# Two token blocks of a mixed Mamba, latent-attention and differential-attention network: the low half of the weight split from two engines to one, and a constant distance table

## The diff under test

From unit `("ssm_out", 2)`, the 23rd of 134, VectorE makes both halves of wlo, one after the other, and GpSimd none. The distance table holds `-sqrt(32) * distance` and serves all heads; the slope moves into the queries, which ScalarE multiplies by 2**(head + 1) as it copies them out of PSUM, and into the factor of VectorE's reduction. The per-head tables on GpSimd, their two buffers and their semaphore are gone.

```diff
@@ -110,6 +110,8 @@
 X_USES = score_bank_uses()
 X_USE = {use: n for n, use in enumerate(X_USES)}
 
+
+WHOLE_FROM = ("ssm_out", 2)
 
 UNITS = unit_plan()
 NU = len(UNITS)
@@ -174,7 +176,8 @@
 
 TAB, TAB_W = {}, 0
 for _name, _w in (("ident", P), ("tri", P), ("mask3", 3 * P), ("causal", 3 * P), ("dist", T * S),
-                  ("cos_s", T * S), ("sin_s", T * S), ("cos_c", P), ("nsin_c", P), ("inv", HR)):
+                  ("cos_s", T * S), ("sin_s", T * S), ("cos_c", P), ("nsin_c", P), ("inv", HR),
+                  ("q_scale", 4)):
     TAB[_name] = (TAB_W, TAB_W + _w)
     TAB_W += _w
 
@@ -320,7 +323,6 @@
         dsr = arena[:, 9216:10240].rearrange("p (r t k) -> p r t k", r=2, t=T)
         od = arena[:, 10240:11264].rearrange("p (t c) -> p t c", t=T)
         osq = arena[:, 11264:11776]
-        dbias = arena[:, 11776:12800].rearrange("p (r c) -> p r c", r=2)
         sgr = arena[:, 0:1024].rearrange("p (r t c) -> p r t c", r=2, t=T)
         hfr = arena[:, 1024:2048].rearrange("p (r t c) -> p r t c", r=2, t=T)
         xsum = arena[:, 2048:4096].rearrange("p (t c) -> p t c", t=T)
@@ -370,7 +372,6 @@
         ds_psum, ds_max, dp_done, da_done = sem("ds_psum"), sem("ds_max"), sem("dp_done"), sem("da_done")
         do_psum, do_ss, do_rs, do_done = sem("do_psum"), sem("do_ss"), sem("do_rs"), sem("do_done")
         lam_exp = sem("lam_exp")
-        bias_done = sem("bias_done")
         lam_pre = sem("lam_pre")
         lam_done = sem("lam_done")
         ln_mv, ln_rs, ln_done = sem("ln_mv"), sem("ln_rs"), sem("ln_done")
@@ -1466,9 +1467,14 @@
                 def qk_out(i):
 
                     made(act, ("qk", l, i))
-                    act.copy(qkt[:, 2 * i:2 * i + 2, :],
-                             G[QK_ORDER.index(i) % 2].rearrange("p (k c) -> p k c", k=2)
-                             ).then_inc(qk_done, 1)
+                    bank = G[QK_ORDER.index(i) % 2]
+                    if i < 2:
+                        for j in range(2):
+                            ins = act.activation(qkt[:, 2 * i + j, :], bank[:, j * S:(j + 1) * S], ACT.Identity,
+                                                 scale=const("q_scale")[:, 2 * i + j:2 * i + j + 1])
+                    else:
+                        ins = act.copy(qkt[:, 2 * i:2 * i + 2, :], bank.rearrange("p (k c) -> p k c", k=2))
+                    ins.then_inc(qk_done, 1)
 
                 split.until(("qk", l, 0))
                 qk_out(0)
@@ -1571,6 +1577,12 @@
                 c = slice(0, UW // 2)
                 dve.tensor_tensor(wlo[:, u % SPL, c], raw[:, u % RAW, c],
                                   whi[:, u % SPL, c].bitcast(F32), ALU.subtract).then_inc(w_lo_v, 1)
+                if u >= UNIT[WHOLE_FROM]:
+                    if u == UNIT[WHOLE_FROM]:
+                        dve.wait_ge(w_lo_p, u)
+                    c = slice(UW // 2, UW)
+                    dve.tensor_tensor(wlo[:, u % SPL, c], raw[:, u % RAW, c],
+                                      whi[:, u % SPL, c].bitcast(F32), ALU.subtract).then_inc(w_lo_p, 1)
 
             split = Splitter(dve, split_one)
 
@@ -2047,12 +2059,11 @@
                     if n >= 2:
                         dve.wait_ge(dp_done, 2 * NH * l + n - 1)
                     h = n // 2
-                    dve.wait_ge(bias_done, NH * l + h + 1)
                     for t in range(T):
 
                         ins = dve.tensor_tensor_reduce(
                             dsr[:, n % 2, t, :], X[n % 2][:, t * S:(t + 1) * S],
-                            dbias[:, h % 2, t * S:(t + 1) * S], -dscale, BIG, ALU.add, ALU.min,
+                            const("dist")[:, t * S:(t + 1) * S], -dscale * 2.0 ** -(h + 1), BIG, ALU.add, ALU.min,
                             nmax[:, 2 * (n % 2) + t:2 * (n % 2) + t + 1])
                     ins.then_inc(ds_max, 1)
 
@@ -2145,6 +2156,8 @@
 
             def split_one(u):
 
+                if u >= UNIT[WHOLE_FROM]:
+                    return
                 pool.wait_ge(w_hi, u + 1)
                 c = slice(UW // 2, UW)
                 pool.tensor_tensor(wlo[:, u % SPL, c], raw[:, u % RAW, c],
@@ -2224,37 +2237,20 @@
             root(N_Y + 2, GW)
             split.until(("z", 7))
             root(N_Y + 3, GW)
-            split.until(("ssm_out", 7))
+            split.until(WHOLE_FROM, -1)
             root(N_H, D)
-            split.until(("ckv", 0))
             root(N_CKV, KV_LORA)
-            split.until(("cq", 1))
             root(N_CQ, Q_LORA)
-            split.until(("mla_out", 3))
             root(N_F, D)
             root_ln(0)
             for l in range(DEPTH):
-                split.until(("qk", l, 1))
-                for h in range(NH):
-
-                    if h >= 2:
-                        pool.wait_ge(ds_max, 2 * (NH * l + h - 1))
-                    pool.tensor_scalar(dbias[:, h % 2, :], const("dist"),
-                                       -2.0 ** (-8.0 * (h + 1) / NH) * HD ** 0.5, None, ALU.mult
-                                       ).then_inc(bias_done, 1)
-
-                    if h - 2 in D_SPLITS:
-                        split.until((D_SPLITS[h - 2][0], l, D_SPLITS[h - 2][1]))
-                split.until(("w_o", l, 2))
                 for t in range(T):
                     pool.wait_ge(do_ss, T * l + t + 1)
                     a = oss[:, NH * t:NH * t + NH]
                     link(pool.tensor_scalar(a, a, 1.0 / VD, LN_EPS, ALU.mult, ALU.add))
                     pool.tensor_tensor(ors[:, NH * t:NH * t + NH], a, neghalf[:, 0:NH], ALU.pow
                                        ).then_inc(do_rs, 1)
-                split.until(("w_o", l, 1))
                 root_ln(1 + 2 * l)
-                split.until(("down", l, FF_UNITS - 1))
                 root_ln(2 + 2 * l)
 
 
@@ -2281,7 +2277,8 @@
     neg = np.where(i[:, None] >= i[None, :], 0.0, NEG).astype(np.float32)
     put("causal", np.concatenate([np.zeros((P, P), np.float32), neg, neg], 1))
     k = np.arange(S)
-    put("dist", np.concatenate([np.abs(t * P + i[:, None] - k[None, :]) for t in range(T)], 1))
+    put("dist", np.concatenate([-HD ** 0.5 * np.abs(t * P + i[:, None] - k[None, :]) for t in range(T)], 1))
+    put("q_scale", 2.0 ** (2 * np.arange(4)[None, :] + 1 + i[:, None] // (2 * HD)))
     w = 2 * np.pi * np.outer(k, k) / S
     for name, f in (("cos_s", np.cos), ("sin_s", np.sin)):
         m = (f(w) / np.sqrt(S)).astype(np.float32)
```

## The program it belongs to

```python
def diff_attention(q, k, v, lam, lam_init, subln_g):        # q, k: (B, 256, 8 heads, 2, 32)
    slopes = jnp.exp2(-8.0 * jnp.arange(1, N_HEADS + 1) / N_HEADS)     # 2**-(h+1)
    scale = HEAD_DIM ** -0.5
    s = jnp.einsum('bqhcd,bkhcd->bhcqk', qi, k) * scale
    dist = jnp.abs(qpos[:, None] - kpos[None, :])
    s = s - slopes[:, None, None, None] * dist
    p = jax.nn.softmax(s, axis=-1)
    a = p[:, :, 0] - lam * p[:, :, 1]
    o = jnp.einsum('bhqk,bkhd->bqhd', a, v)
    ...
def second_block(...):
    h = layer_norm(x, ln_in_g, ln_in_b)
    for l in range(2):
        ...                     # q, k, v, u = h @ w_in; a = diff_attention; f = fourier_mix(u)
        h = layer_norm(ALPHA * h + concat(a, f) @ w_o, ...)
        h = layer_norm(ALPHA * h + (silu(h @ w_g) * (h @ w_up)) @ w_down, ...)
```

## Where the time went without the edit

| | |
|---|---|
| median of three runs | 1054.21 us (1048.5 to 1057.42) |
| profiled execution | 1048.13 us, span 1046.3 us |
| busy: TensorE / VectorE / ScalarE / GpSimd | 980.0 / 527.5 / 475.9 / 520.0 us |
| GpSimd's half of wlo, L2150 | 134 times, mean 3176 ns, 425.3 us |
| VectorE's half of wlo, L1572 | 134 times, mean 1391 ns, 186.4 us |
| whi on ScalarE, L1151 | 134 times, mean 1910 ns |
| first bias table of a layer on GpSimd, L2242 | 1.51 and 1.50 us in the chain |
| TensorE's waits for the gated product, L470 on L2126 | 7.8 us, 4 times |
| granted clock of TensorE, mean | 0.99 |

### Its profile

The page is one execution under the profiler, slowest core; times in us unless marked ns, Lnnn a source line. Parts: engine busy times, 40 slices in busy tenths (PEclk is TensorE's granted clock), DMA queues, the critical chain, the costliest instruction groups (busy, mean ns, idle before and its releaser), DMA issues.

```text
span 1046.3 us, 13636 instructions
## 1 busy us (share of the span) xinstructions
PE 980.0 (94%) x5086; PEld 798.3 (76%) x5086; DVE 527.5 (50%) x915; ACT 475.9 (45%) x748; POOL 520.0 (50%) x240
## 2 busy tenths in 40 slices
PE   9989899998989898999989999998998989999995
PEld 6989678786878776877668888886876767888884
DVE  4887787644574646375632223236375442232234
ACT  5565545544565642574243434342474334343340
POOL 5433873473523244552635565563752445655652
PEclk9999999999999999999999999999999999999998
DMA  9554212363342243431344454554422324555520
GB/s 370 192 172 151 106 56 84 118 237 126 121 149 94 81 161 127 155 121 41 122 173 178 171 201 174 194 196 161 161 82 81 121 86 156 201 174 194 195 81 40
DMA packets 21803, 151.77 MB, mean 145 GB/s; under 512 B 2544, under 2 KB 2928, under 8 KB 3824
## 3 DMA queue, kind: packets, MB, share of 16 engines
q1 hardware_dynamic: 19872, 142.62, 38.3%
q10 hardware_dynamic: 1872, 8.34, 2.1%
HBM read 149.90 MB, written 1.05 MB: 144 GB/s over the span
## 4 chain that ended last, share of the span: by engine, by line
PE 76%; DVE 11%; ACT 6%; issue 3%; POOL 2%; DMA 1%; SPq 0%; POOLq 0%; DVEq 0%; ACTq 0%
PE ps L470 15%; PE ps L476 15%; PE ps L472 15%; PE ps L1000 3%; ACT whi L1151 3%; PE ps L494 2%; PE ps L496 2%; PE ps L498 2%; PE ps L514 2%; DVE wlo L1572 2%; PE ps L532 2%; PE ps L628 1%; PE ps L1017 1%; DVE res L1997 1%; DVE small L1986 1%
## 5 line engine op out<-in xcount | busy, mean ns | idle before, releaser
L2150 POOL TENSOR_TENSOR wlo<-raw,whi 128x1024 fp32r<-128x1024 f32 x134 | 425.3, 3176 | 411.2 <-ACT whi L1151 411.2
L1151 ACT CAST whi<-raw 128x2048 fp32r<-128x2048 f32 x134 | 255.7, 1910 | 189.9 <-PE ps L476 163.4
L1572 DVE TENSOR_TENSOR wlo<-raw,whi 128x1024 fp32r<-128x1024 f32 x134 | 186.4, 1391 | 277.6 <-ACT whi L1151 277.2
L470 PE MATMUL ps<-whi,ahi 128*128 128x512 f32 (+1 forms) x416 | 162.2, 390 | 7.8 <-DVE arena L2126 7.8
L472 PE MATMUL ps<-wlo,ahi 128*128 128x512 f32 (+1 forms) x416 | 161.1, 387 | 0.0
L476 PE MATMUL ps<-whi,alo 128*128 128x512 f32 (+1 forms) x416 | 156.0, 387 | 0.0
L470 PE MATMUL ps<-whi,bhi 128*128 128x512 f32 (+1 forms) x302 | 118.7, 393 | 3.5 <-issue 2.7
L472 PE MATMUL ps<-wlo,bhi 128*128 128x512 f32 (+1 forms) x302 | 116.1, 384 | 0.0
L470 PEld LDWEIGHTS ps<-whi,ahi 128*128 128x128 f32 x416 | 78.1, 188 | 24.9 <-DVE arena L2126 9.1
L476 PE MATMUL ps<-whi,blo 128*128 128x512 f32 (+1 forms) x302 | 93.2, 384 | 0.0
L476 PEld LDWEIGHTS ps<-whi,alo 128*128 128x128 f32 x416 | 78.1, 188 | 15.8
(11 more groups left out here) (276 smaller groups left out, 1653.3 us busy)
## 6 DMA issues: line engine op xcount, KB each, us to landing
raw<-in_wstream SPq DMA_DIRECT2D x134, 1024.0 KB, 4.8
par<-in_params ACTq DMA_DIRECT2D x5, 1024.0 KB, 5.2
tab<-in_tables ACTq DMA_DIRECT2D x1, 1352.0 KB, 9.0
res<-in_x SPq DMA_DIRECT2D x2, 512.0 KB, 4.6
out<-res SPq DMA_DIRECT2D x2, 512.0 KB, 2.6
wfs<-in_wf ACTq DMA_DIRECT2D x1, 512.0 KB, 9.8
par<-in_params ACTq DMA_DIRECT2D x1, 512.0 KB, 12.2
arena<-in_wsmall ACTq DMA_DIRECT2D x1, 256.0 KB, 8.6
```

Source lines behind the costliest of these rows:

```text
L470: pe.matmul(banks[t][b][:, 0:cw], h_, wh[:, i, c], start=st, stop=False, skip_group_check=True)
L1151: act.copy(whi[:, u % SPL, :], raw[:, u % RAW, :]).then_inc(w_hi, 1)
L1572: dve.tensor_tensor(wlo[:, u % SPL, c], raw[:, u % RAW, c], whi[:, u % SPL, c].bitcast(F32), ALU.subtract).then_inc(w_lo_v, 1)
L2150: pool.tensor_tensor(wlo[:, u % SPL, c], raw[:, u % RAW, c], whi[:, u % SPL, c].bitcast(F32), ALU.subtract).then_inc(w_lo_p, 1)
```

## Measured

The kernel now needs 0.81% more time.

The changed kernel takes 1060.05 us (median of 20 executions, 1055.53 to 1065.80) where the kernel before takes 1050.66 us (20 executions, 1046.65 to 1057.72). The ratio is 1.0081 with a 95% interval of 1.0062 to 1.0101, so it is slower by about 9 us.

A forecast was written before the change was run, and what follows sets the result against it. The prediction took TensorE to bound the kernel and summed +1.6 - 2 + 1.6 + 1 - 2 to about nothing, so 1054 us, between 1045 and 1062, with 0.76 for within 1% and 0.10 for slower by over 1%.

The forecast's parts named there:

- That TensorE bounds the kernel, and that the splits are hidden in the long feed-forward stretches: Whole kernel: TensorE busy 980.0 of 1046.3 us; in long feed-forward stretches the moved halves bring nothing by themselves.
- The norms: Layer norms: 1.2 us behind before the residual sum at three, 0.5 us ahead between token tiles at four; 1.6 us slower.
- The starts of the two attentions: Wait for the first scores: VectorE's second half ends some 2.5 us earlier than GpSimd's half and bias table; 2 us back.
- A split ahead of the feed-forward's start: Split in front of the first feed-forward product: costs about 0.8 us, twice.
- Four more halves inside each attention: Inside each attention: four more VectorE halves cost perhaps 0.5 us a layer, +1 us in the sum.
- The latent attention: Latent attention: may give back 1 to 3 us where GpSimd was late, -2 us in the sum.
- The slow side that the prediction named: Norms, feed-forward starts, attention heads: VectorE's queue shows the extra 1.23 us, centring stays slow; 12 us more, 1066 us.

## Afterwards

### Why the prediction was right and wrong

**The main cause.** The change made TensorE's single waits longer, and after long waits TensorE's granted clock fell from 2.4 to 1.2 GHz more often. Nearly all of the loss is products at half clock. In the two profiles TensorE runs the same 5086 products and is idle 66.3 and 66.2 us; its busy time grew by 9.4 us and the span by 9.3. With the products matched one by one, the 90 that ran at half clock only in the changed kernel made it 11.9 us later, the 22 that did so in both 0.6 us; the 12 that did so only in the kernel before gave 1.8 us back, and the other 4961 gave 1.4 us back. Single waits of over 2 us between products went from 3 to 10 with this change.

Over all executions with a recorded clock its mean was 0.987 before and 0.978 after. It has two levels, so twice the missing share times the span is the time at half clock:

| kernel | executions | mean time, us | mean time at half clock, us |
|---|---|---|---|
| before | 23 | 1050.8 | 26.6 |
| changed | 20 | 1060.0 | 46.0 |
| changed, four long waits filled with unread products | 7 | 1057.5 | 36.5 |
| changed, all long waits filled | 10 | 1051.8 | 23.5 |
| before, the same four waits filled | 10 | 1050.9 | 24.8 |
| changed in the second block only | 5 | 1057.2 | 38.4 |
| constant table alone, GpSimd splits as before | 10 | 1050.2 | 31.0 |

In the profiles 11 to 12 us of half clock lie behind the last product, where TensorE has no work left and nothing is lost. In the 13 executions of the kernel before that ran beside the one with all long waits filled, the two means are 1052.0 and 28.8 us. The 31.0 us with the constant table alone lie inside the scatter of the kernel before (16.7 to 40.1 us).

Among the executions of one kernel the time follows the time at half clock, by a straight-line fit, with 0.40 us per us (before, correlation 0.97) and 0.52 us per us (changed, 0.91). The 19.4 us between the two kernels are then worth 7.8 to 10.1 us, and 9.3 were measured. The Trainium skill, "TensorE: Matmul & The Clock Gate", Terms, puts the penalty at about the throttled time times the missing share of the clock, which is one half here; the two slopes lie near it.

The test by intervention agrees too. With unread products in the long waits, and every split left on VectorE, the changed kernel took 1050.81 us, ratio 0.9995 (0.9967 to 1.0023) to the kernel before. The same kind of products in four waits of the kernel before brought nothing (ratio 1.0014, 0.9991 to 1.0037), so it is not the products as such.

Point by point:

- **That TensorE bounds the kernel, and that the splits are hidden in the long feed-forward stretches: right.** From the start to the end of the first feed-forward's long part the changed kernel went from 6.9 to 6.7 us late, with VectorE doing both halves.
- **The norms, forecast at +1.6 us: the prices right, one place missed.** VectorE was to lose 1.2 us to a second half ahead of the residual sum at three of the four norms, and to come out 0.5 us ahead between the two token tiles at all four, as the centring of the second tile would no longer be stretched. The extra halves cost 1.2 us each, and the centring went from 3.07 to 1.27 us. The three later norms cost some 0.8 us each in TensorE's order (4.0 to 4.8 us late at the first of them, 6.7 to 7.6 and 6.6 to 7.4 at the others), where 1.2 - 0.5 = 0.7 was forecast; TensorE's turning of the second tile there stands behind 12 products on the first tile, which comes later by both extra halves. The first norm cost 0.5 us (4.4 to 4.9) where 0.5 was to come back. A split stands ahead of its residual sum too, as VectorE's timeline before shows:

```profile
383.00 1.23 DVE L1572 TENSOR_TENSOR wlo<-raw,whi 128x1024 fp32r<-128x1024 f32 x1 [4.21 <-ACT whi L1151]
384.14 1.28 DVE L1846 SCALAR_TENSOR_TENSOR res<-res,ps 128x512 f32<-128x512 f32 x2
```

With that place the forecast's own prices give 4 x 0.7 = 2.8 us, and about 3 came. On the stretch: the operation reads two tensors of SBUF beside GpSimd's split, began at 519.91, 0.4 us behind that split, and ended 1.1 us after the split's end at 521.89. The Trainium skill, "SBUF — State Buffer", section "SBUF: two separate sides", says that such an operation and one of GpSimd that reads SBUF share a port pair, which the one that starts first holds for its whole instruction while the other waits; the trace agrees.
- **The starts of the two attentions, forecast at -2 us: right in size, the cause only half.** The changed kernel gained 1.1 us at each. The prediction gave it to VectorE's earlier second half as well as to the missing tables on GpSimd; with the constant table alone, and GpSimd splitting as before, the same 1.1 us came.
- **A split ahead of the feed-forward's start, forecast at +0.8 us twice: the wait right, the rest missing.** TensorE's wait for the gated product grew from 1.82 to 2.39 us, 0.6 us. But behind it products started 0.42 us apart instead of 0.23 until 544.9, and within three microseconds another 1.6 us were lost; the same in layer 1.
- **Four more halves inside each attention, forecast at +1 us: too much.** The lateness moved by 0.2 us in each.
- **The latent attention, forecast at -2 us: the gain came, and more than it was lost.** At its start the kernel before waited 1.84 us and then ran at half clock for 3.4 us; the changed kernel did neither, and went from 1.7 us late at 288 us to 1.9 us early at 304. Then it lost 4.4 us, from 340 to 354, at half clock behind a wait of 2.13 us that had been 0.99 us. With the change in the second block alone this place also had a clock of 0.92, though GpSimd still made its halves there, so no single profile prices it.

**The step that failed** is the sum: it added and took off waits, and took the pace of TensorE's products as fixed, although the chain is three quarters TensorE. The sum of waits by itself was nearly right: idle time did not change. The term that was left out is the clock, worth about +9 us. The forecast of about no change was wrong. That the measured +0.81% still lies within 1%, and 1060.05 us between 1045 and 1062, is owed to their width and not to the working; the 1054 us that it started from were also 3.5 us above the 1050.66 us of twenty executions. The slow side that the prediction named, 1066 us by VectorE's queue with the centring still stretched, did not come either: the centring took 1.27 us.

**What stays open.** Which of the waits lets the clock fall in a given execution: with the constant table alone it fell behind a wait of 1.82 us that is as long in the kernel before, where it did not fall. How much of the loss the first block's splits carry: with the change in the second block alone the ratio was 1.0073 (1.0042 to 1.0104), which overlaps that of the whole change. And what the kernel before would gain if all of its long waits were filled: only four of them were, so it is not shown that the changed kernel is as fast as the kernel before when both are filled.

### What to carry to other kernels

When work moves to another engine, look at what it does to the longest single waits of TensorE, and not only to their sum: here the sum stayed at 66 us and the kernel lost 9 us. Where such a kernel already fills its waits with unread products, the fillings have to be sized again after every change that lengthens a wait. Read the clock over many executions before a fall is put down to a place, and compare idle time with busy time first: equal idle time and more busy time for the same instructions point to the clock.

### What the runs showed of the hardware

- In the changed kernel's profile the four stretches at half clock from 340 us to the last product began behind single waits of 2.13 to 2.39 us; none came behind its waits of 2.68 and 2.73 us at the norms. With four waits filled, the clock fell behind the same wait of 2.73 us (0.83 from 720 to 740 us). So the length of the wait alone did not decide it.
- Executions of the kernel before differ by up to 11 us (1046.2 to 1057.5 us), and nearly all of that goes with the granted clock (0.992 to 0.981, correlation 0.97).
- A VectorE operation of 1.28 us took 3.07 us beside a GpSimd operation, while VectorE's half of the split, at 1.23 us beside GpSimd's and 1.22 us without, was not stretched there. GpSimd was: its half, started 0.04 us behind VectorE's, took 3.44 us, and 2.38 us where no such half ran beside it.
